# Sums of squares and inverse roots in column and row groups of the TensorE array

## The chip, the cores and the metric

The kernel runs on one core of one Trainium2 chip. The metric is the device time of one execution in microseconds, as the median of several runs. A profiled execution, taken apart from those runs, gives the trace.

The engines are TensorE (PE in the profile; PEld is its loading of the stationary operand), VectorE (DVE), ScalarE (ACT), GpSimd (POOL) and SyncE (SP), which issues the transfers. Each works through its own list of instructions and waits for others at semaphores.

## The reference, cut to what matters

A trunk of two layers runs over a prompt of 512 tokens and over 8 sample sequences of 8 tokens each (576 tokens together, width 1024). Layer 0 is even, layer 1 odd; each layer is a feed-forward, a mixer and a second feed-forward. The change concerns the even layer alone: the sums of squares with which heads are normalised.

```python
_l2n:  x * rsqrt(sum(x * x over the head) + eps)      # q and k of the delta heads (4 x 128), kk of the RWKV heads (8 x 64)
q = _l2n(_heads(q, H_A)) * (DK_A ** -0.5)
k = _l2n(_heads(k, H_A))
kk = _l2n(_heads(kb * w['k_k'][i], H_B))
...
o_a = (_rms(o_a) * w['gain_a'][i]).reshape(b, t, V_A) * jax.nn.silu(z)
...
yc = y - jnp.mean(y, -1, keepdims=True)
y = yc * lax.rsqrt(jnp.mean(jnp.square(yc), -1, keepdims=True) + GN_EPS)
y = y.reshape(b, t, V_B) * w['lnx_gain'][i] + w['lnx_bias'][i]
bonus = jnp.sum(r_h * k_h * w['r_k'][i], -1, keepdims=True) * v_h
y = (y + bonus.reshape(b, t, V_B)) * gb
```

The first three normalisations belong to the even input projection, the last two to the mixer's outputs. Features lie on partitions and tokens in columns, so a sum over a head is a sum over partitions. PE forms it by a matmul with a 0/1 matrix, ACT takes the root, DVE the reciprocal, and a second matmul spreads each head's value back over its partitions.

## The kernel before, in words

`build` chains phases: a dense chain (feed-forward and even input projection), the prompt part of the even mixer, the even tail (its sample part, with the output scaling of the prompt) together with the next dense chain, the odd mixer, and a last dense chain. Weight matmuls take fp32 values split in a high and a low part: ACT copies the high part (L173), DVE subtracts (L177), and PE makes three products (L1539, L1541, L1543).

**Even input projection.** `Stage("proj_even")` goes through 31 weight tiles (36 steps, as the first five are done in two halves). PE's list is written out in `dense_chain`: after or within the products of certain steps, counted by `even_at(n)`, stands work of `EvenGates`. `rank` (L763) makes the low-rank products, `columns` turns rows. After steps 24, 25 and 26 `sums` (L770, matmul L784) adds up squares for kk, q and k. After steps 27 to 30 `spread` 8 to 11 (L788, matmul L800) spreads the inverse roots of kk, and in and after steps 31 to 34 `spread` 0 to 7 those of q and k. The two PSUM banks of pair 3 serve all of these, one half of the tokens (288 columns) in each. A sum is eight matmuls (four tiles, two halves), all into partitions 0 to 7 of the bank, with a window of eight columns of `packs`; those of q and k accumulate in one set. A spread is two matmuls with an 8x128 selection. Around them stand `squares` (L838) and `root` (L851) on ACT, `inverse` (L898), `key` (L912 to L919) and `unit` (L903) on DVE. `spread` i waits for DVE's use of spread i - 1; spread 0 waits for `unit11`, that is `key(3)`. `constants` (L725 to L748) on POOL makes the windows and the selections.

**Even tail.** `even_tail` has one list of steps for each engine (`even_tail_orders`, L2869). A PE step takes bank number (position modulo 8) and first waits for whoever empties that bank eight steps earlier (`even_tail_release`, L2888). PE's matmuls all go through `mm` (L3033), but for those of `TokenRoots`. `sums` (L2824, matmul L2829) makes 16 matmuls of 128 columns, four chunks of tokens and four tiles, into partitions 0 to 31 of one bank: `suma` for the delta heads, `var` for the RWKV heads. `root` (L2840) on ACT and `invert` (L2847) on DVE follow. `broadcast` (L2852, matmul L2855) fills one bank for one tile with four matmuls of 32 rows: `spa0` to `spa3` and `spy0` to `spy3`. On PE `spread_y(t)` (L3067) sets `spy`t and a gate product `gate`t one behind the other; `spread_y(2)` and `spread_y(3)` stand behind the sample part's mean and the products of the delta state. `sample_sums` (L2835) and `sample_broadcast` (L2861) do the same for the 64 sample tokens.

On DVE `normed_a` (L3344) uses `spa`, four products (L3439) make the delta output, L3443 spreads U over sequences, and `output_y(t)` (L3350, L3354, L3357) uses `spy`t and `gate`t. `delta_state` (L3364) adds the state products, L3458 centres the sample part of y, L3476 to L3485 make its output, and L3490 belongs to the RWKV state. POOL makes `TokenRoots.constants` (L2807 to L2819), the decayed states (L3003) and products over sequences (L2986). SP loads states at the start, the next weights after `RY`, and stores the delta state in two halves after `S1b` and `S3b`.

`of_delta` (L3145, matmul at L3151 through L3033) is a job of the tail that the change leaves alone. It writes four groups of 32 partitions in turn:

```python
for t in range(2):
    for j in range(NSEQ // 2):
        for g in range(2):
            for a in range(2):
                last = mm(b[64 * g + 32 * a:64 * g + 32 * a + 32, t * P:(t + 1) * P],
                          own(v, 2 * t + g, a, j), S4[:, 2 * t + g, 4 * a + j], start=j == 0,
                          stop=j == NSEQ // 2 - 1)
```

The output projection starts with DVE: it adds a state part (L3490) and splits the eight tiles of the mixer's output (L177), and PE's first products wait for each split tile.

Of the kernel before, what the change touches and what calls it, by code (L numbers as in the profile page):

```python
# [17 lines left out]
P = 128  # L18
D = 1024
# [674 lines left out]
class EvenGates:  # L694
# [3 lines left out]
    def __init__(self, k, s, stage, mod):  # L698
# [6 lines left out]
        self.roots = [k.square[0:8], k.arena[0:8, 6 * D + T:6 * D + 2 * T]]  # L705
# [19 lines left out]
    def constants(self, pool):  # L725
        k, of_qk, of_kk = self.k, spreads_of_qk(self.k), spreads_of_kk(self.k)
        for pack in self.packs:
            pool.memset(pack, 0.0).then_inc(self.filled, 1)
        pool.memset(of_qk, 1.0).then_inc(self.filled, 1)
        pool.memset(of_kk, -1.0).then_inc(self.filled, 1)  # L730
        pool.memset(self.resets, 1.0).then_inc(self.filled, 1)
        pool.wait_ge(self.filled, 5)
        pool.memset(self.packs[0][:, 31:32], 1.0).then_inc(self.shaped, 1)
        pool.wait_ge(self.shaped, 1)
        pool.memset(self.packs[1][0:64, 30:31], 1.0).then_inc(self.shaped, 1)
        pool.wait_ge(self.shaped, 2)
# [4 lines left out]
        pool.wait_ge(self.shaped, 4)  # L741
        pool.affine_select(out=of_qk, in_=of_qk, compare_op=ALU.is_equal, fill=0.0, base=0,
                           pattern=[[-1, 8], [0, P]], channel_multiplier=1).then_inc(self.shaped, 1)
        for half in range(2):
            pool.wait_ge(self.shaped, 5 + half)
            v = of_kk[:, :, 64 * half:64 * half + 64]
            pool.affine_select(out=v, in_=v, compare_op=ALU.is_equal, fill=0.0, base=-half,
                               pattern=[[-2, 4], [0, 64]], channel_multiplier=1).then_inc(self.shaped, 1)  # L748
# [17 lines left out]

    def finished_count(self, tile):
        return self.order.index(tile) + 1

    def sums(self, pe, g):  # L770
        k = self.k
        of_kk = g == 2
        if of_kk:
            pe.wait_ge(self.shaped, 7)
# [12 lines left out]

    def spread(self, pe, i):  # L788
# [9 lines left out]
        matrix = spreads_of_kk(self.k)[:, i - 8] if of_kk else spreads_of_qk(self.k)[:, i]  # L798
        for a in range(2):
            last = pe.matmul(self.k.psum_pair(3)[:, a, 0:HALF], matrix, self.roots[of_kk][:, a * HALF:(a + 1) * HALF],  # L800
                             start=True, stop=True)
# [47 lines left out]
    def root(self, act, of_kk):  # L849
        act.wait_ge(*self.q.after("pe", "sums2" if of_kk else "sums1"))  # L850
        act.activation(self.roots[of_kk].rearrange("p (a t) -> p a t", a=2), two_halves(self.k.psum_pair(3), HALF)[0:8],  # L851
                       ACT.Sqrt, bias=self.k.eps[0:8, 0:1]).then_inc(*self.q.did("act", f"root{of_kk}"))
# [124 lines left out]
def spreads_of_qk(k):  # L977
    return k.arena[0:8, LOW:LOW + 8 * T].rearrange("p (i t) -> p i t", t=T)[:, :, 300:300 + P]

def spreads_of_kk(k):
    return k.arena[0:8, LOW + 4 * T:LOW + 8 * T].rearrange("p (i t) -> p i t", t=T)[:, :, 428:428 + P]
# [1811 lines left out]
class TokenRoots:  # L2794

    def __init__(self, k, s, take):
        self.units, self.sample_units = 8 * NCH, 8
        self.spread = take(4 * NCH * P)[0:self.units]
        self.pack = {x: take(64) for x in "ay"}  # L2800
        self.roots = {x: take(P)[0:self.units] for x in "ay"}
        self.inverses = {x: take(P)[0:self.units] for x in "ay"}
# [4 lines left out]
    def constants(self, pool):  # L2807
# [5 lines left out]
        for i in range(2):  # L2813
# [3 lines left out]
        v = self.spread.rearrange("p (u i) -> p u i", i=64)  # L2817
        pool.affine_select(out=v, in_=v, compare_op=ALU.is_equal, fill=0.0, base=0,
                           pattern=[[-1, self.units], [0, 64]], channel_multiplier=1).then_inc(self.ready, 1)  # L2819
# [4 lines left out]
    def sums(self, pe, x, bank, tile):  # L2824
        pe.wait_ge(self.ready, 1)
# [13 lines left out]
    def root(self, act, x, bank, eps, scale):  # L2839
        return act.activation(self.roots[x], bank[0:self.units, 0:P], ACT.Sqrt, bias=eps[0:self.units], scale=scale)  # L2840
# [11 lines left out]
    def broadcast(self, pe, x, bank, t):  # L2852
        for c in range(NCH):
            i = 4 * c + t
            last = pe.matmul(bank[:, c * P:(c + 1) * P], self.spread[:, i * P:(i + 1) * P], self.inverses[x],  # L2855
                             start=True, stop=True)
# [12 lines left out]
def even_tail_orders():  # L2869
# [37 lines left out]
def even_tail(k, shared, early, prompt_stored, stored):  # L2907
# [44 lines left out]
    with own_semaphores(nc, shared):  # L2952
# [9 lines left out]
        with own_block(nc, shared) as block:  # L2962
# [55 lines left out]
            def _(pe):  # L3018
# [43 lines left out]
                def spread_a(t):  # L3062
                    pe.wait_ge(*after("dve", "inva"))
                    b = claim(f"spa{t}")
                    done(f"spa{t}", roots.broadcast(pe, "a", b, t))

                def spread_y(t):  # L3067
                    pe.wait_ge(*after("dve", "invy"))
                    b = claim(f"spy{t}")
                    done(f"spy{t}", roots.broadcast(pe, "y", b, t))  # L3070
# [113 lines left out]
                spread_a(0)  # L3184
                spread_a(1)
                spread_a(2)
                spread_a(3)
# [49 lines left out]
                spread_y(2)  # L3237
# [3 lines left out]
                spread_y(3)  # L3241
# [81 lines left out]
            def _(dve):  # L3323
# [136 lines left out]
                output_y(2)  # L3460
                dve.wait_ge(*after("act", "roota_s"))
# [3 lines left out]
                output_y(3)  # L3465
# [989 lines left out]
```

## Time and profile before

| | |
|---|---|
| median of 3 runs | 2619.78 us (2615.86 to 2620.95) |
| profiled execution, its own time | 2625.72 us |
| its span in the trace | 2624.0 us |
| mean granted clock of PE | 0.979 |
| PE busy | 2519.7 us, 96% |
| DVE busy | 1606.0 us, 61% |
| ACT busy | 1053.8 us, 40% |
| POOL busy | 656.3 us, 25% |
| even input projection, steps with the gates | about 560 to 717 us |
| even tail | 927.6 to 1003.6 us |

### The profile page before, as it was taken

Reading aid. Unit: us, or ns where it says so; the run is one execution under the profiler, and the core shown is the slowest. Engines: PE = TensorE matmul, PEld = TensorE weight load, DVE = VectorE, ACT = ScalarE, POOL = GpSimd, SP = SyncE. Lnnn points to the kernel's source line nnn. Section 1 sums busy time; section 2 is a strip of 40 time slices with the busy share of each in tenths; the row PEclk is TensorE's granted clock in tenths of the full one; section 3 lists DMA queues with packets and bytes.
Section 4 is the critical chain, followed back from the end, with each engine's and each line's share of the span. In section 5 each row is a group of like instructions: output and inputs, shape, how many; then the busy total and the mean of one; then the engine's idle time right before and its main releaser. Section 6 shows DMA issues by size and latency. Waiting matters only on the chain. (4 is left out here: it accounts for less than half of the span.)

```text
span 2624.0 us, 52845 instructions
## 1 busy us (share of the span) xinstructions
PE 2519.7 (96%) x22912; PEld 2369.2 (90%) x22912; DVE 1606.0 (61%) x2302; ACT 1053.8 (40%) x1544; POOL 656.3 (25%) x504
## 2 busy tenths in 40 slices
PE   6999999999988899999999999999999779999998
PEld 4999999898877778999999999999989669999997
DVE  5678725665465556777843687852744366677825
ACT  4444514455244422544532544432432333444523
POOL 0455201000020032265500065500100312355301
PEclk8999999999989999999999999999999879999999
DMA  6232455741100024222265322255651222222324
GB/s 241 104 122 97 151 194 166 257 146 57 35 3 3 3 81 152 73 95 91 95 214 168 122 81 97 97 184 178 233 203 65 77 69 97 67 95 95 101 83 131
DMA packets 82991, 303.32 MB, mean 116 GB/s; under 512 B 9392, under 2 KB 17088, under 8 KB 81352
## 3 DMA queue, kind: packets, MB, share of 16 engines
q1 hardware_dynamic: 82760, 299.95, 34.2%
q8 instruction: 181, 2.97, 0.5%
q14 instruction: 50, 0.41, 0.0%
HBM read 289.16 MB, written 10.76 MB: 114 GB/s over the span
## 5 line engine op out<-in xcount | busy, mean ns | idle before, releaser
L177 DVE TENSOR_TENSOR weights_r<-work,weights_r 128x1024 fp32r<-128x1024 f32 (+2 forms) x284 | 359.5, 1266 | 260.6 <-ACT weights_r L173 260.5
L173 ACT ACTIVATE weights_r<-work 128x1024 fp32r<-128x1024 f32 (+2 forms) x284 | 272.8, 961 | 440.4 <-PE banks L1441 222.6
L1422 POOL TENSOR_TENSOR rows<-rows,consts 128x288 f32<-128x288 f32 (+3 forms) x64 | 82.0, 1281 | 701.3 <-ACT consts L1686 701.3
L1541 PE MATMUL banks<-low_r,weights_r 128*128 128x288 f32 (+1 forms) x968 | 230.1, 298 | 0.0
L1440 PE MATMUL banks<-big_r,weights_r 128*128 128x288 f32 x768 | 227.1, 296 | 0.0
L1441 PE MATMUL banks<-h_r,weights_r 128*128 128x288 f32 x768 | 226.7, 295 | 0.0
L1439 PE MATMUL banks<-h_r,weights_r 128*128 128x288 f32 x768 | 226.5, 295 | 0.0
L1541 PE MATMUL banks<-big_r,weights_r 128*128 128x288 f32 (+2 forms) x864 | 217.0, 298 | 0.0
L177 DVE TENSOR_TENSOR ring_r<-work,ring_r 128x1024 fp32r<-128x1024 f32 (+1 forms) x109 | 145.0, 1330 | 114.4 <-ACT ring_r L173 114.4
L1539 PE MATMUL banks<-h_r,weights_r 128*128 128x288 f32 (+1 forms) x824 | 205.2, 307 | 5.8 <-DVE big_r L439 5.8
L1543 PE MATMUL banks<-h_r,weights_r 128*128 128x288 f32 (+1 forms) x824 | 198.7, 299 | 0.0
L1539 PE MATMUL banks<-low_r,weights_r 128*128 128x288 f32 (+2 forms) x752 | 188.5, 301 | 6.9 <-DVE low_r L177 6.8
L173 ACT ACTIVATE ring_r<-work 128x1024 fp32r<-128x1024 f32 (+1 forms) x109 | 105.2, 965 | 201.6 <-PE banks L1543 101.7
L1543 PE MATMUL banks<-low_r,weights_r 128*128 128x288 f32 (+2 forms) x752 | 185.3, 297 | 0.0
L1439 PE MATMUL banks<-low_r,weights_r 128*128 128x288 f32 x576 | 170.1, 295 | 0.0
L1440 PE MATMUL banks<-low_r,weights_r 128*128 128x288 f32 x576 | 169.9, 295 | 0.0
L1441 PE MATMUL banks<-low_r,weights_r 128*128 128x288 f32 x576 | 169.4, 294 | 0.0
L1539 PEld LDWEIGHTS banks<-h_r,weights_r 128*128 128x128 f32 x824 | 140.3, 190 | 26.7 <-issue 10.1
L1541 PEld LDWEIGHTS banks<-low_r,weights_r 128*128 128x128 f32 x968 | 163.8, 189 | 0.0
L1541 PEld LDWEIGHTS banks<-big_r,weights_r 128*128 128x128 f32 x864 | 150.6, 191 | 0.4
L1539 PEld LDWEIGHTS banks<-low_r,weights_r 128*128 128x128 f32 x752 | 129.1, 190 | 18.8 <-issue 9.6
L1441 PEld LDWEIGHTS banks<-h_r,weights_r 128*128 128x128 f32 x768 | 144.9, 189 | 0.0
(585 smaller groups left out, 7044.3 us busy)
## 6 DMA issues: line engine op xcount, KB each, us to landing
work<-w_ff_dram SPq DMA_DIRECT2D x117, 512.0 KB, 3.4
h<-w_mod_dram SPq DMA_DIRECT2D x48, 768.0 KB, 5.3
consts<-w_ff_dram SPq DMA_DIRECT2D x59, 512.0 KB, 3.4
work<-w_down_dram SPq DMA_DIRECT2D x55, 512.0 KB, 3.6
big_buf<-w_mod_dram SPq DMA_DIRECT2D x24, 768.0 KB, 5.9
consts<-w_down_dram SPq DMA_DIRECT2D x33, 512.0 KB, 3.6
work<-w_down_dram SPq DMA_DIRECT2D x33, 384.0 KB, 3.4
work<-w_mod_first_dram SPq DMA_DIRECT2D x24, 512.0 KB, 12.1
```

Source lines behind the costliest of these rows:

```text
L173: return act.activation(high, raw, ACT.Copy)
L177: return engine.tensor_tensor(low, raw, high.bitcast(F32), ALU.subtract)
L1422: pool.tensor_tensor(k.rows[:, c], k.rows[:, c], k.square[:, c], ALU.add).then_inc(added, 1)
L1439: pe.matmul(out, low[:, w], x_high, start=j == 0, stop=False)
L1440: pe.matmul(out, high[:, w], x_low, start=False, stop=False)
L1441: last = pe.matmul(out, high[:, w], x_high, start=False, stop=j == KT // 2 - 1)
L1539: pe.matmul(out[a], low[:, w], x[a][0], start=begins, stop=False)
L1541: pe.matmul(out[a], high[:, w], x[a][1], start=False, stop=False)
L1543: last = pe.matmul(out[a], high[:, w], x[a][0], start=False, stop=closes)
```

## The change

In the projection the sum of tile i and half a goes to the 32 partitions 32 * ((i + 2a) % 4), so eight matmuls use all four column groups, each with a window of 32 columns. Roots and reciprocals are taken on 128 partitions. `spread` takes its 32 rows of the roots and of the selection, so its two halves lie in two different row groups, and write two banks as before. In the tail `sums` puts tile t into column group t, and `broadcasts` makes all four tiles' matmuls in turn, tile t from row group t into a bank of its own. All four `spy` stand together ahead of the four gate products, and the last `output_y` ahead of the state sums. POOL makes the selections in pieces of 32 partitions.

```diff
@@ EvenGates.__init__, constants
-        self.roots = [k.square[0:8], k.arena[0:8, 6 * D + T:6 * D + 2 * T]]
+        self.roots = [k.square, k.arena[:, 6 * D + T:6 * D + 2 * T]]
...
+        for j in range(4):
+            rows = slice(32 * j, 32 * j + 32)
+            pool.wait_ge(self.shaped, 4 + 2 * j)
+            pool.affine_select(out=of_qk[rows], in_=of_qk[rows], compare_op=ALU.is_equal, fill=0.0, base=0,
+                               pattern=[[-1, 2], [0, P]], channel_multiplier=1).then_inc(self.shaped, 1)
+            pool.wait_ge(self.shaped, 5 + 2 * j)
+            v = of_kk[rows].rearrange("p (e i) -> p e i", e=2)
+            pool.affine_select(out=v, in_=v, compare_op=ALU.is_equal, fill=0.0, base=0,
+                               pattern=[[-1, 2], [0, 64]], channel_multiplier=1).then_inc(self.shaped, 1)
+        pool.wait_ge(self.shaped, 12)
...
+    def root_rows(self, i, a):
+        at = 32 * ((i + 2 * a) % 4)
+        return slice(at, at + 32)
@@ EvenGates.sums
-        per_tile = 2 if of_kk else 1
-        for i in range(4):
-            j = i if of_kk else 4 * g + i
-            at = 32 - per_tile * (j + 1)
-            for a in range(2):
-                last = pe.matmul(k.psum_pair(3)[0:8, a, 0:HALF], self.packs[of_kk][:, at:at + 8],
-                                 self.part(i)[:, a * HALF:(a + 1) * HALF], start=j == 0, stop=j == (3 if of_kk else 7))
+        at = 30 if of_kk else 31 - g
+        for a in range(2):
+            for i in range(4):
+                rows = self.root_rows(i, a)
+                last = pe.matmul(k.psum_pair(3)[rows, a, 0:HALF], self.packs[of_kk][:, at:at + 32],
+                                 self.part(i)[:, a * HALF:(a + 1) * HALF], start=g != 1, stop=g != 0)
@@ EvenGates.spread
+            rows = self.root_rows(i % 4, a)
+            last = pe.matmul(self.k.psum_pair(3)[:, a, 0:HALF], matrix[rows], self.roots[of_kk][rows, a * HALF:(a + 1) * HALF],
                              start=True, stop=True)
@@ TokenRoots
-        self.spread = take(4 * NCH * P)[0:self.units]
+        self.spread = take(NCH * P)
...
+        for t in range(4):
+            if t:
+                pool.wait_ge(self.ready, t)
+            v = self.spread[32 * t:32 * t + 32].rearrange("p (u i) -> p u i", i=64)
+            pool.affine_select(out=v, in_=v, compare_op=ALU.is_equal, fill=0.0, base=0,
+                               pattern=[[-1, 2 * NCH], [0, 64]], channel_multiplier=1).then_inc(self.ready, 1)
...
-                i = 4 * c + t
-                last = pe.matmul(bank[0:self.units, 0:P], self.window(x, i, self.units), tile(t)[:, c * P:(c + 1) * P],
-                                 start=i == 0, stop=i == 4 * NCH - 1)
+                last = pe.matmul(bank[32 * t:32 * t + 32, 0:P], self.window(x, c, 32), tile(t)[:, c * P:(c + 1) * P],
+                                 start=c == 0, stop=c == NCH - 1)
...
+    def broadcasts(self, pe, x, banks):
+        last = [None] * 4
         for c in range(NCH):
+            for t in range(4):
+                rows = slice(32 * t, 32 * t + 32)
+                last[t] = pe.matmul(banks[t][:, c * P:(c + 1) * P], self.spread[rows, c * P:(c + 1) * P],
+                                    self.inverses[x][rows], start=True, stop=True)
@@ even_tail, PE
+                def spread_roots(x):
+                    pe.wait_ge(*after("dve", f"inv{x}"))
+                    b = [claim(f"sp{x}{t}") for t in range(4)]
+                    for t, last in enumerate(roots.broadcasts(pe, x, b)):
+                        done(f"sp{x}{t}", last)
...
                 done("ry", last)
+                spread_roots("y")
                 pe.wait_ge(loaded, 16)
-                spread_y(0)
-                spread_y(1)
+                for t in range(4):
+                    gate(t)
                 pe.wait_ge(*after("dve", "RY"))
...
-                spread_y(2)
                 pe.wait_ge(*after("dve", "Uw"))
                 delta_state(0)
                 delta_state(1)
-                spread_y(3)
@@ even_tail, DVE
                 output_y(2)
+                output_y(3)
                 dve.wait_ge(*after("act", "roota_s"))
                 roots.sample_invert(dve, "a").then_inc(*did("inva_s"))
                 delta_state(0)
                 delta_state(1)
-                output_y(3)
```

## Rows read from the trace of the kernel before

**Rows 1.** The page, part 1: busy us, share of the span, instructions.
```profile
PE 2519.7 (96%) x22912; PEld 2369.2 (90%) x22912; DVE 1606.0 (61%) x2302; ACT 1053.8 (40%) x1544; POOL 656.3 (25%) x504
```

**Rows 2.** Stretch, length, busy PE, PEld, DVE, ACT, POOL (count); granted clock; DMA.
```profile
611.00:715.00 104.00, 104.00 (x644) 87.57 (x643) 49.39 (x68) 34.13 (x49) 0.00 (x0) 1.00 0.15 48
964.96:998.47 33.51, 33.51 (x266) 24.86 (x266) 28.01 (x44) 4.79 (x11) 10.59 (x10) 0.90 0.36 146
966.50:973.30 6.80, 6.80 (x48) 5.96 (x48) 5.62 (x8) 0.77 (x2) 4.44 (x4) 0.50 0.00 0
720.70:731.00 10.30, 7.71 (x128) 7.14 (x128) 8.08 (x16) 5.62 (x10) 2.46 (x7) 0.50 0.01 2
```

**Rows 3.** Timeline of PE at a sum: start us, us, what.
```profile
615.37 4.05 PE L784 MATMUL banks<-big_buf,work 128*8 128x288 f32 x16
```

**Rows 4.** Timeline of PE at a spread.
```profile
647.74 1.23 PE L800 MATMUL banks<-work 8*128 8x288 f32 x4
```

**Rows 5.** Instructions of L784 and L800: records, ns min/median/max, first and last start.
```profile
L784 PE MATMUL banks<-big_buf,work x48: 406/406/410, 615.4 to 640.6; 128*8 128x288 f32 x48
...
L800 PE MATMUL banks<-consts,work x32: 401/401/505, 676.3 to 709.8; 8*128 8x288 f32 x32
...
L800 PE MATMUL banks<-work x16: 401/401/505, 647.7 to 672.5; 8*128 8x288 f32 x16
```

**Rows 6.** Timeline of PE in the tail: sum, `of_delta`, spreads, delta state.
```profile
943.45 3.68 PE L2829 MATMUL banks<-big_buf,work 128*32 128x128 f32 x32
...
951.57 1.95 PE L3033 MATMUL banks<-work 128*32 128x128 f32 x64
...
963.77 4.73 PE L2855 MATMUL banks<-work 32*128 32x128 f32 x32
...
979.05 1.15 PE L2855 MATMUL banks<-work 32*128 32x128 f32 x8
...
986.85 1.99 PE L3033 MATMUL banks<-work 64*128 64x512 f32 x8
```

**Rows 7.** Timeline of DVE in the tail; in brackets the idle time before.
```profile
964.96 1.64 DVE L3344 SCALAR_TENSOR_TENSOR big_buf<-banks,params,big_buf 128x512 f32<-128x512 f32 x2 [0.39 <-PE banks L2855]
...
968.53 0.75 DVE L3344 SCALAR_TENSOR_TENSOR big_buf<-banks,params,big_buf 128x512 f32<-128x512 f32 x1 [0.96 <-PE banks L2855]
969.20 3.50 DVE L3439 TENSOR_TENSOR big_buf<-big_buf 128x512 f32<-128x512 f32 x4
972.62 2.35 DVE L3443 TENSOR_TENSOR work<-work,consts 128x1024 f32<-128x1024 f32 x2
975.88 0.94 DVE L2847 RECIPROCAL work<-work 32x128 f32<-32x128 f32 x1 [0.92 <-ACT work L2840]
...
979.17 0.42 DVE L3454 COPY h<-banks 128x256 f32<-128x256 f32 x1 [1.12 <-PE banks L3033]
...
981.10 1.24 DVE L3354 TENSOR_TENSOR h<-h,big_buf 128x512 f32<-128x512 f32 x1
...
983.83 0.69 DVE L3354 TENSOR_TENSOR h<-h,big_buf 128x512 f32<-128x512 f32 x1
```

**Rows 8.** Timelines at spread 0 of the projection: DVE's key, PE's spread.
```profile
674.54 0.81 DVE L912 SCALAR_TENSOR_TENSOR work<-big_buf,params,banks 128x576 f32<-128x576 f32 x1
...
676.30 1.23 PE L800 MATMUL banks<-consts,work 8*128 8x288 f32 x4
```

**Rows 9.** Timelines at the head of the tail: POOL, DVE, PE.
```profile
930.16 2.11 POOL L2818 TENSOR_SCALAR_AFFINE_SELECT work<-work 32x2048 f32<-32x2048 f32 x1
...
930.31 2.10 DVE L3375 TENSOR_TENSOR work<-work,consts 128x128 f32<-128x128 f32 x1
...
939.45 1.12 PE L3033 MATMUL banks<-h,consts 128*128 128x512 f32 x2 [1.55 <-DVE work L3407]
```

**Rows 10.** Timeline of PE at the output projection and after the input projection.
```profile
1007.78 0.53 PE L1539 MATMUL banks<-low_r,weights_r 128*128 128x288 f32 x2 [0.48 <-DVE low_r L177]
...
721.02 2.04 PE L2346 MATMUL banks<-rows,consts 4*128 4x128 f32 x8 [3.99 <-PEq L991]
```

More of the change, by code:

```diff
@@ L740, in constants @@
         pool.memset(self.resets[:, TP:T].rearrange("p (c i) -> p c i", i=TS)[:, :, 0:1], 0.0).then_inc(self.shaped, 1)
[L741 to L748, printed above, removed]
+        for j in range(4):
[8 more added lines that the diff above has]
+        pool.wait_ge(self.shaped, 12)
     def rank(self, pe, name, i):
@@ L773, in sums @@
         if of_kk:
-            pe.wait_ge(self.shaped, 7)
+            pe.wait_ge(self.shaped, 12)
             pe.wait_ge(*self.q.after("act", "sig_r3"))
@@ L797, in spread @@
             pe.wait_ge(*self.q.after("dve", f"unit{i - 1}"))
-        matrix = spreads_of_kk(self.k)[:, i - 8] if of_kk else spreads_of_qk(self.k)[:, i]
+        matrix = spreads_of_kk(self.k) if of_kk else spreads_of_qk(self.k)[:, i // 4]
         for a in range(2):
-            last = pe.matmul(self.k.psum_pair(3)[:, a, 0:HALF], matrix, self.roots[of_kk][:, a * HALF:(a + 1) * HALF],
+            rows = self.root_rows(i % 4, a)
+            last = pe.matmul(self.k.psum_pair(3)[:, a, 0:HALF], matrix[rows], self.roots[of_kk][rows, a * HALF:(a + 1) * HALF],
                              start=True, stop=True)
@@ L850, in root @@
         act.wait_ge(*self.q.after("pe", "sums2" if of_kk else "sums1"))
-        act.activation(self.roots[of_kk].rearrange("p (a t) -> p a t", a=2), two_halves(self.k.psum_pair(3), HALF)[0:8],
-                       ACT.Sqrt, bias=self.k.eps[0:8, 0:1]).then_inc(*self.q.did("act", f"root{of_kk}"))
+        act.activation(self.roots[of_kk].rearrange("p (a t) -> p a t", a=2), two_halves(self.k.psum_pair(3), HALF),
+                       ACT.Sqrt, bias=self.k.eps[:, 0:1]).then_inc(*self.q.did("act", f"root{of_kk}"))
     def soft(self, act, part):
@@ L977, in spreads_of_qk @@
 def spreads_of_qk(k):
-    return k.arena[0:8, LOW:LOW + 8 * T].rearrange("p (i t) -> p i t", t=T)[:, :, 300:300 + P]
+    return k.arena[:, LOW:LOW + 2 * T].rearrange("p (i t) -> p i t", t=T)[:, :, 300:300 + P]
 def spreads_of_kk(k):
-    return k.arena[0:8, LOW + 4 * T:LOW + 8 * T].rearrange("p (i t) -> p i t", t=T)[:, :, 428:428 + P]
+    return k.arena[:, LOW + 4 * T + 428:LOW + 4 * T + 428 + P]
 @contextmanager
@@ L2797, in __init__ @@
     def __init__(self, k, s, take):
-        self.units, self.sample_units = 8 * NCH, 8
-        self.spread = take(4 * NCH * P)[0:self.units]
+        self.spread = take(NCH * P)
         self.pack = {x: take(64) for x in "ay"}
-        self.roots = {x: take(P)[0:self.units] for x in "ay"}
-        self.inverses = {x: take(P)[0:self.units] for x in "ay"}
+        self.roots = {x: take(P) for x in "ay"}
+        self.inverses = {x: take(P) for x in "ay"}
+        self.sample_units = 8
         self.sample_roots = {x: take(64)[0:self.sample_units] for x in "ay"}
@@ L2816, in constants @@
         pool.wait_ge(self.filled, 6)
-        v = self.spread.rearrange("p (u i) -> p u i", i=64)
-        pool.affine_select(out=v, in_=v, compare_op=ALU.is_equal, fill=0.0, base=0,
-                           pattern=[[-1, self.units], [0, 64]], channel_multiplier=1).then_inc(self.ready, 1)
+        for t in range(4):
[4 more added lines that the diff above has]
+                               pattern=[[-1, 2 * NCH], [0, 64]], channel_multiplier=1).then_inc(self.ready, 1)
+        pool.wait_ge(self.ready, 4)
     def window(self, x, i, units):
@@ L2824, in sums @@
     def sums(self, pe, x, bank, tile):
-        pe.wait_ge(self.ready, 1)
+        pe.wait_ge(self.ready, 4)
         for c in range(NCH):
             for t in range(4):
-                i = 4 * c + t
-                last = pe.matmul(bank[0:self.units, 0:P], self.window(x, i, self.units), tile(t)[:, c * P:(c + 1) * P],
-                                 start=i == 0, stop=i == 4 * NCH - 1)
+                last = pe.matmul(bank[32 * t:32 * t + 32, 0:P], self.window(x, c, 32), tile(t)[:, c * P:(c + 1) * P],
+                                 start=c == 0, stop=c == NCH - 1)
         return last
@@ L2839, in root @@
     def root(self, act, x, bank, eps, scale):
-        return act.activation(self.roots[x], bank[0:self.units, 0:P], ACT.Sqrt, bias=eps[0:self.units], scale=scale)
+        return act.activation(self.roots[x], bank[:, 0:P], ACT.Sqrt, bias=eps, scale=scale)
     def sample_root(self, act, x, bank, eps, scale):
@@ L3060, in bonus_of, with gate @@
                     done(f"bonus{t}", mm(b, k.mask("block64"), bonus_p(t)))
[L3062 to L3070, printed above, removed]
+                def spread_roots(x):
[3 more added lines that the diff above has]
+                        done(f"sp{x}{t}", last)
+                def gate(t):
                     b = claim(f"gate{t}")
@@ L3183, in _ @@
                 bonus_of(3)
[L3184 to L3187, printed above, removed]
+                spread_roots("a")
                 pe.wait_ge(*after("dve", "P2"))
```

4 lines of the change are left out of this document (removed), and 6 rows, old and new, of tables (dve, pe).

## The prediction

> **What bounds the kernel now.** I read the page first: TensorE (PE) is busy 96% of the span [rows 1]. Such a share covers stages with different limits, so I then took busy time by stretches for the two places that the change touches. From 611 to 715 us, the part of the even input projection where the gates are worked out, PE is busy in all of the 104 us at the full granted clock; VectorE (DVE) has 49 us of work there and ScalarE (ACT) 34 [rows 2]. What PE is given there to do is the time. In the even tail (the sample part of the even mixer, 927 to 1004 us) the lead changes hands. From DVE's first use of the spread roots at 964.96 to the end of its last output at 998.47 PE is busy in all of the 33.5 us and DVE in 28.0 [rows 2]; DVE's timeline shows waits of 0.96 and 1.12 us for PE [rows 7]. PE leads, but DVE follows close behind. One stretch there has half the clock, 966.5 to 973.3 [rows 2].
>
> **Part 1: sums in the projection.** Each of three groups is eight fp32 matmuls, and the trace shows two records for each. In one group of columns they follow one another: 16 records in 4.05 us [rows 3]. One record lasts 406 ns [rows 5] and they overlap, so the step is (4.05 - 0.41) / 15 = 0.243 us. Afterwards the eight matmuls lie on four column groups, two each, so the queue is four records deep: 12 steps x 0.243 = 2.9 us less per group, **8.7 us** for three. Can four column groups run at once? The tail's own `of_delta` does it: 64 records of 32 columns take 1.95 us, against 3.68 us for 32 records of the same shape in the tail's sum on one group [rows 6]. That is 0.030 against 0.115 us a record, four at a time with nothing lost.
>
> **Part 2: spreading in the projection.** Twelve insertions (32 + 16 records, four each [rows 5]) of 1.23 us [rows 4]. Now the two halves take different row groups and different banks, so two records deep instead of four, with the step of part 1, as the columns are the same 288: 2 x 0.243 = 0.48 us each, **5.8 us** for twelve. Two row groups with a load of 128 columns each also stand in the trace: eight records of 64 rows and 512 columns for two heads take 1.99 us [rows 6]; by the step of part 1 (0.243 x 512 / 288 = 0.43 us) they would need 3.5 one after another. The bounds for both parts are nothing (groups that don't overlap) and the full 14.5 us. I take the full sum, since the nearest rows show full overlap.
>
> What covers the rest of this stage: roots and reciprocals keep their length, as they now work on 128 partitions with the same 576 elements in each. The tightest hand-off is spread 0, in the middle of a weight tile: it waits for the key scaling, which ends at 674.54 + 0.81 = 675.35, and PE arrives at 676.30 [rows 8]. The spread ahead of it is 0.48 us shorter, so 0.95 us of slack becomes 0.47 and nothing is late. GpSimd's (POOL's) eight smaller selections replace three more than 100 us before they are needed: nothing. No DMA moves in this stage; SP's waits follow the products.
>
> **Part 3: the tail.** The sum for the delta heads: 32 records in one group become four queues of eight, (3.68 - 0.27) / 31 x 24 = 2.65 us less [rows 6]. PE leads here, so all that follows up to the spreading starts 2.65 us earlier. Spreading for the delta heads: four steps of eight records become one step with four row groups into four banks. Eight records on one row group last 1.15 us [rows 6], so all four banks are ready together near 962.3, and DVE's first use moves from 964.96 to about 962.4, 2.6 us earlier. Four row groups at once appear in no row: the bounds are one at a time (4 x 1.15 less the overlap, some 4 us) and four at a time (1.15 us). I take four, by the two row groups and the four column groups above.
>
> From there DVE becomes the bound. PE took 10.6 us from the end of the first spreading (963.77 + 4.73, less the overlap, 968.4) to the second at 979.05 [rows 6]; the second sum is 2.65 us shorter and the half clock until 973.3 takes 2.4 of it, so 5.6 us remain and PE gets there near 968. The reciprocal that it waits for ends at 962.4 + 3.0 + 3.5 + 2.35 + 0.94 = 972.2: four scalings of 0.75, the products, U spread over sequences, the reciprocal itself [rows 7]. So the second short sum brings nothing more: PE waits 4 us. DVE's list from 964.96 to 998.47 contains 5.5 us without work [rows 2]. I leave 0.8 us for its many short hand-offs to itself, and 0.8 us more, since four gate products (1.1 us each) now stand ahead of the mean of the sample part, which DVE needs after the second output: 3.9 us go. One product that POOL's work stretched (1.24 us against 0.69 for the next of its kind [rows 7]) no longer meets it: 0.6 less. Sum: 2.6 + 3.9 + 0.6 = **7.1 us**. `outy3` ahead of the state sums costs nothing in the sum, as the same work is only reordered; behind it wait the second half of the first state product on PE and SP's store of the first two heads, which still has 9 us until its consumer. GpSimd's products of U's follow the short sum and are earlier.
>
> At the head of the tail POOL's fill and selection shrink from 2048 to 512 elements per partition, the selection in four pieces. DVE's addition of 128 elements lasts 2.10 us while the one selection runs [rows 9]; PE later waits 1.55 us for DVE [rows 9]. About **0.7 us** comes back, between 0 and 1.5.
>
> The end of the tail carries over: the first products of the output projection wait for DVE's splits (0.48 us at 1007.78 [rows 10]), so DVE's shift is the shift of what follows.
>
> **The clock.** PE's new 4 us wait is of the kind that the trace shows ahead of the half clock: after 3.99 us without work PE starts at 721.02 within a stretch at 1.2 GHz of 10.3 us [rows 2, 10]. The old stretch from 966.5 (it followed spreading on one row group, not a pause) should go. I charge the new wait with 3.4 us at half clock: 1.7 us of lost work, of which DVE hides 0.3: **1.4 us**; between 0 and 4.
>
> **Sum.** 14.5 + 7.1 + 0.7 - 1.4 = 20.9 us. The profiled execution took 2625.72 us (span 2624.0), 5.9 above the median of the runs, 2619.78; it becomes 2604.8, and the median, by the same difference, **2599 us**.
>
> The Trainium skill, "TensorE: Matmul & The Clock Gate", Part 3 (Packing small matmuls), gives 3.07 times for four row groups. By that each spreading in the tail would take 4 / 3.07 = 1.3 us, an estimate from that page, and the sum would fall by some 0.3 us.
>
> **Rivals.** (1) Matmuls start in the order of the program, so the second record of one can only overlap the first of the next: two at a time. Sums then save 1.7 us each (5.1), spreadings 0.24 (2.9), and the tail 4.2 instead of 7.1, with the clock and head terms as above: 12 us, 2608. Against it speaks `of_delta`, in the same order of groups, with 64 records in 1.95 us; two at a time would be 3.5 [rows 6]. The Trainium skill, the same page and section, says that matmuls start and end strictly in program order. Chance 0.10: by that rule the time is this rival's; the trace's row disagrees with it.
> (2) Row groups of 32 don't overlap, column groups do: 8.7 from the projection and 2.5 in the tail, 11 us, 2609. For: no row has 32-row groups together. Chance 0.06.
> (3) Nothing overlaps, and the change doesn't do what it says: 2620. Against it stand both rows used above. Chance 0.05.
> (4) Slower: after the wait at the second spreading the clock stays at 1.2 GHz. Each us of it costs half a us where PE leads. To eat up 22 us it would have to last some 45 us, through the output projection; at 54 us the time would be 2625. The longest stretch after a pause in the middle of the program is 10.3 us [rows 2]. Chance 0.03.
>
> **How the numbers follow.** The forecast has 0.76, with its own range of 2593 to 2605 (no clock loss and the runs' low end, 3.9 below the median; or 4 us of clock loss and weaker row groups). Rivals 1 and 2 end near 2608 and 2609, so the range is 2593 to 2609, with about 0.85 to 0.9 inside. A measurement here tells about 0.2% (5.2 us) from no change: faster 0.92 (forecast, 1, 2), same 0.05 (rival 3), slower 0.03.
>
> **What would show it.** Right: sums of 16 records in about 1.1 us, spreads of four in 0.75; in the tail 32 records in 1.1 us for each of the four big steps; PE idle for 3 to 5 us ahead of the second spreading with DVE unbroken; 611 to 715 us shortened by 14.5. Wrong: if 16 records take 2.3 us (rival 1), if spreads keep 1.2 us (rival 2), if DVE waits for PE after 972 because of a long half clock, or if POOL's selections hold DVE up anew.

## The result and the profile after

Five runs of the changed kernel have a median of 2611.44 us (2607.78 to 2613.72), against 2619.93 for the kernel before: a ratio of 0.9965, 95% interval 0.9954 to 0.9976. That is 8.5 us less, where 20.9 were forecast (2599, range 2593 to 2609). The profiled execution has a span of 2607.1 us and took 2608.86.

**Where the time went.** The same places in both profiled executions, in us:

| place | before | after | shift |
|---|---|---|---|
| first sum of the projection | 615.37 | 613.63 | -1.7 |
| last spreading product of the projection | 709.8 | 693.7 | -16.1 |
| first product of the tail | 927.68 | 909.82 | -17.9 |
| DVE's first use of the spread roots | 964.96 | 944.42 | -20.5 |
| DVE adds the first RWKV state (RS0) | 998.53 | 983.56 | -15.0 |
| end of the span | 2624.0 | 2607.1 | -16.9 |

The projection gave 14.4 us. The tail gained 2.7 up to the first use of the roots (20.54 less 17.86) and lost 5.6 behind it. The 1.7 us at the start are chance: a stretch at half clock stands there in every profiled execution, here of 13.7 us instead of 17.1. Another 1.8 us came between projection and tail and 1.9 behind the tail; the traces show no step of the change that would cause them. The 2.7 are uncertain too: over the same piece, with the tail unchanged, `before` took 37.3 us and `proj_alone` (below) 39.7.

The timeline of PE in the projection, after (start us, us, what), answers to [rows 3, 4, 8]:
```profile
613.63 1.18 PE L789 MATMUL banks<-big_buf,work 128*32 128x288 f32 x16
...
637.39 0.76 PE L806 MATMUL banks<-work 32*128 32x288 f32 x4
...
664.04 0.76 PE L806 MATMUL banks<-consts,work 32*128 32x288 f32 x4
```
The timeline of DVE there, the key's scaling ahead of spread 0:
```profile
662.76 0.81 DVE L918 SCALAR_TENSOR_TENSOR work<-big_buf,params,banks 128x576 f32<-128x576 f32 x1
```
A sum of 16 records takes 1.18 us for 4.05, a spreading of four 0.76 for 1.23. The key's scaling ends at 663.57 and PE's spread 0 starts at 664.04: 0.47 us of slack are left, as reckoned.

The timeline of PE in the tail, after; in brackets the idle time ahead and what ended it [rows 6]:
```profile
925.12 1.08 PE L2838 MATMUL banks<-big_buf,work 128*32 128x128 f32 x32
...
943.23 1.17 PE L2866 MATMUL banks<-work 32*128 32x128 f32 x32
...
945.38 1.08 PE L2838 MATMUL banks<-h,work 128*32 128x128 f32 x32
...
954.80 2.09 PE L2866 MATMUL banks<-work 32*128 32x128 f32 x32 [4.67 <-DVE work L2856]
956.82 5.17 PE L3044 MATMUL banks<-big_buf 128*128 128x512 f32 x8
...
964.09 1.09 PE L3044 MATMUL banks<-work 64*128 64x512 f32 x2 [0.72 <-DVE h L3355]
966.17 3.37 PE L3044 MATMUL banks<-work 64*128 64x512 f32 x6 [0.99 <-DVE h L3355]
969.47 1.96 PE L2872 MATMUL banks<-work 8*128 8x64 f32 x8
```
Both sums and the first spreading are as short as forecast (1.08 and 1.17 us; 3.68 and 4.73 before). Then PE waits 4.67 us for the reciprocal and does the second spreading in 2.09 us; further on it waits 0.72 and 0.99 us until DVE frees banks for the state products, and the small products behind take twice their time. Busy time by stretches, after (length; busy us and count of PE, PEld, DVE, ACT, POOL; granted clock; DMA share, GB/s), shows why [rows 2]:
```profile
611.00:699.10 88.10, 88.10 (x633) 78.83 (x632) 48.38 (x68) 32.22 (x47) 0.00 (x0) 1.00 0.18 56
944.42:984.24 39.82, 33.43 (x244) 20.42 (x246) 29.93 (x46) 8.64 (x17) 11.11 (x10) 0.70 0.39 152
953.00:959.80 6.80, 5.00 (x36) 3.23 (x37) 5.49 (x9) 0.42 (x1) 4.70 (x5) 0.50 0.45 162
966.60:983.70 17.10, 17.10 (x56) 9.18 (x54) 9.60 (x19) 3.49 (x6) 0.00 (x0) 0.50 0.39 154
```
Two stretches have half the clock (1.2 GHz): 6.8 us that begin inside the long wait, and 17.1 us that begin 0.4 us after the second of the two short ones. In the second PE is busy throughout and DVE for 9.6 us. DVE's timeline shows the same from its side [rows 7]:
```profile
944.42 2.73 DVE L3349 SCALAR_TENSOR_TENSOR big_buf<-banks,params,big_buf 128x512 f32<-128x512 f32 x4 [0.39 <-PE banks L2866]
947.06 4.55 DVE L3444 TENSOR_TENSOR big_buf<-big_buf 128x512 f32<-128x512 f32 x4
951.53 2.35 DVE L3448 TENSOR_TENSOR work<-work,consts 128x1024 f32<-128x1024 f32 x2
953.81 0.94 DVE L2856 RECIPROCAL work<-work 128x128 f32<-128x128 f32 x1
...
956.91 0.75 DVE L3355 SCALAR_TENSOR_TENSOR h<-h,params,banks 128x512 f32<-128x512 f32 x1 [1.16 <-PE banks L2866]
957.77 1.50 DVE L3359 TENSOR_TENSOR h<-h,big_buf 128x512 f32<-128x512 f32 x1
...
971.48 0.48 DVE L3472 SCALAR_TENSOR_TENSOR big_buf<-banks,params,big_buf 128x256 f32<-128x256 f32 x1 [1.06 <-PE banks L2872]
...
983.56 0.69 DVE L3495 TENSOR_TENSOR work<-work,banks 128x512 f32<-128x512 f32 x1 [3.12 <-PE banks L3044]
```
DVE, once it has started at 944.42, has no wait until the second spreading, as forecast. From 970 on it waits for PE again and again, at last 3.12 us for the first RWKV state. From the first use of the roots to the end of RS0 it takes 39.8 us, against 34.3 before.

### The profile page after: what moved, and what is told of

Read it like the earlier page. It is cut to its first block and busy times, and to the rows that moved or that the text cites. A ratio compares the mean times of both kernels' runs of the same rounds, so it can differ in the third digit from the quotient of the medians.

```text
span 2607.1 us, 52851 instructions
## 1 busy us (share of the span) xinstructions
PE 2498.2 (96%) x22912; PEld 2351.1 (90%) x22912; DVE 1604.1 (62%) x2302; ACT 1053.7 (40%) x1544; POOL 658.1 (25%) x512
```

## The experiments

All ratios are to the kernel before on the same chip, with 95% intervals. "Low" is time at the granted clock 0.5 between DVE's first use of the spread roots and the end of RS0 ("roots to RS0") in the profiled execution. So the last two columns come from one execution of each kernel, the medians from 4 to 12.

| kernel | median us | ratio (interval) | roots to RS0, us | low, us |
|---|---|---|---|---|
| changed | 2611.44 | 0.9965 (0.9954-0.9976) | 39.8 | 23.9 |
| proj_alone | 2605.99 | 0.9942 (0.9930-0.9954) | 31.1 | 0 |
| tail_alone | 2623.38 | 1.0007 (0.9999-1.0016) | 39.7 | 23.9 |
| filled_wait | 2607.05 | 0.9948 (0.9935-0.9961) | 35.0 | 10.2 |
| filled_second | 2602.54 | 0.9930 (0.9917-0.9942) | 32.3 | 6.8 |
| filled_both | 2599.39 | 0.9921 (0.9907-0.9934) | 30.6 | 0 |
| thin_fill | 2599.78 | 0.9920 (0.9907-0.9932) | 31.9 | 3.4 |
| gates_between | 2603.00 | 0.9930 (0.9918-0.9943) | 33.9 | 10.2 |
| sums_only | 2607.37 | 0.9948 (0.9935-0.9960) | 38.4 | 17.1 |
| inv_early | 2599.19 | 0.9918 (0.9905-0.9930) | 31.2 | 6.8 |
| copies_early | 2608.48 | 0.9950 (0.9938-0.9963) | 39.5 | 23.9 |
| inv_between | 2608.07 | 0.9944 (0.9930-0.9958) | 38.0 | 20.5 |
| ny_first | 2599.68 | 0.9920 (0.9907-0.9934) | 33.0 | 13.7 |

**The parts alone.** `proj_alone` has the diff's hunks for `EvenGates` and its two helper functions, `tail_alone` the hunks for `TokenRoots` and `even_tail`.

> Only the projection's part of the change; the tail as before. Theory (the projection gives what was reckoned, and the tail of the changed kernel gives part of it back through stretches at half clock): 611 to 715 us shorter by 14 to 14.5, the time 14 us below the kernel before (about 2606), so below the changed kernel too. Rival 1 (the projection's gain is lost again in the blocks behind it, as its end moves the clock's stretches): 8 to 9 us below before, the whole of what the change gives. Rival 2 (the 1.7 us that the profile of after shows ahead of 611 belong to the change): the first 600 us are shorter by 1.7 us here too.

> Only the tail's part of the change; the projection as before. Theory: DVE's first use of the spread roots comes 2 to 2.5 us earlier, but from there to the end of the first added state (RS0) DVE takes 38 to 41 us against 34.3 of before, as PE runs at half clock after its wait of 4 to 5 us for the reciprocal: the time is 2 to 6 us above the kernel before. Rival (the low clock of the one profile of after was chance, the tail gains what was reckoned): DVE takes 29 to 31 us, the time is 5 to 7 us below before.

The projection's part alone is 15 us faster, so it alone is faster than the whole change. The tail's part alone gains nothing (2.5 us above before by the medians, and the interval includes 1). Its profile repeats stretches of 6.8 and 17.1 us at half clock behind waits of 4.59, 0.72 and 0.99 us, so they were no chance of one execution:
```profile
969.50:976.30 6.80, 5.22 (x36) 3.31 (x37) 5.50 (x10) 0.42 (x1) 4.92 (x5) 0.50 0.53 195
983.10:1000.20 17.10, 17.10 (x56) 9.12 (x54) 9.70 (x19) 3.71 (x7) 0.00 (x0) 0.50 0.40 154
```
Ten of its twelve runs took 2622.1 to 2626.3 us at a mean granted clock of 0.974 to 0.977; the two at 0.979 took 2614.0 and 2617.6. The 1.7 us ahead of 611 are chance: at the start `proj_alone` has 13.7 us of half clock, like the changed kernel, but `sums_only` (below), with the same projection, has 17.1, as before. The old tail in the profile of `proj_alone`, by stretches and on PE's timeline:
```profile
950.43:981.50 31.07, 31.06 (x270) 22.51 (x270) 28.78 (x45) 5.57 (x12) 10.13 (x10) 1.00 0.41 167
```
```profile
949.24 3.83 PE L2861 MATMUL banks<-work 32*128 32x128 f32 x32
...
954.05 3.68 PE L2835 MATMUL banks<-h,work 128*32 128x128 f32 x32
```
With no half clock the old order takes 31.1 us from roots to RS0, not the 34.3 on which the forecast was built. PE has no gap there: the longer second sum and the spreadings one by one fill its time until DVE is ready.

**Filling the waits with useless products.** Products go into banks that PE has claimed already; they are overwritten later.
```diff
+ b = [claim(f"sp{x}{t}") for t in range(4)]
+ if x == "y":
+     pe.wait_ge(loaded, 16)
+     for t in range(4):
+         mm(b[t], w2[:, t * P:(t + 1) * P], big_p(G_B))
  pe.wait_ge(*after("dve", f"inv{x}"))
- b = [claim(f"sp{x}{t}") for t in range(4)]
```
This is `filled_wait`. `filled_second` has, instead,
```diff
  b = claim("suma_s")
+ for t in range(3):
+     mm(b, w2[:, t * P:(t + 1) * P], big_p(G_B))
  done("suma_s", roots.sample_sums(pe, "a", b, sq_a_s))
```
`filled_both` has both, and `thin_fill` puts four products of 64 columns in the place of each added one of 512: half the columns (not a quarter, as its expectation has it), in about the same time (3.79 us for the first filler, 3.70 with 512).

> The changed kernel, and PE does four more products of 128 x 512 (about 4.2 us at full clock) into the four banks of the second spreading ahead of its wait for the reciprocal; they are overwritten. Theory (the wait of 4.7 us brings the clock down, and the low clock feeds itself): neither the stretch near 953 nor the long one near 966 to 984 appears, the second spreading takes 1.1 us instead of 2.1, DVE takes 31 to 34 us from the first use of the roots to RS0 instead of 39.8: 5 to 8 us below the changed kernel. Rival 1 (the thin products behind it, of 64 and 8 rows with no product of 128 rows between them, keep the clock down by themselves): the stretch near 953 goes, the one from 966 stays: 1 to 2 us below. Rival 2 (the new order's waits for banks cost the time, not the clock): no change beyond 1 us.

> The changed kernel with the second filler alone: three products of 128 x 512 ahead of the sample part's sum, about 3.3 us of PE; the wait of 4.7 us ahead of the second spreading stays. Theory 1 (the long stretch follows PE's waits for banks and the thin products there, not the wait for the reciprocal): the stretch of 6.8 us near 953 stays, the one of 17.1 us shrinks to 7 us or less, the time falls by 6 to 9 us, to 2602 to 2605. Theory 2 (the first wait is the root, and the clock stays low once it fell): both stay, the added 3.3 us lengthen the tail: 2611 or more.

> As filled_wait (PE's wait for the reciprocal filled with four products that are overwritten), and three more products of 128 x 512 into the bank of the sample part's sum ahead of it, where PE otherwise waits for banks (1.59 and 0.55 us in filled_wait). Theory (waits bring the clock down): the stretch at half clock of 10.2 us from 965.7 goes as well, DVE takes 31 to 32 us from the first use of the roots to RS0 (35.0 in filled_wait, 39.8 in the changed kernel): 2 to 3 us below filled_wait, near 2604. Rival (thin products do it): the stretch stays, and the added products lengthen the tail by 0 to 2 us: 2607 to 2609.

> As filled_both, but the added products have 64 columns instead of 512, four for each one, so that PE is busy about as long with a quarter of the moving columns (16 products ahead of the second spreading, 12 ahead of the sample part's sum). Theory A (idle PE brings the clock down, so any work in the waits holds it): as filled_both, no stretch at half clock between 945 and 980, 2598 to 2601. Theory B (it is the columns that PE works through that count, and short thin products count little): the stretches come back nearly as in the changed kernel, 2606 to 2612.

More work made the kernel faster. By the ratios, against the changed kernel, the first filler gives 4.5 us (the two intervals overlap), the second 9.2, both 11.5. Busy time by stretches: `filled_both` has no half clock from roots to RS0; of `filled_second`, roots to RS0 and its one stretch:
```profile
943.60:974.23 30.63, 29.47 (x260) 17.42 (x262) 29.63 (x45) 5.69 (x12) 11.16 (x10) 1.00 0.42 169
```
```profile
944.78:977.09 32.31, 27.38 (x252) 17.75 (x254) 29.66 (x45) 5.69 (x12) 11.29 (x10) 0.89 0.40 160
953.60:960.40 6.80, 5.06 (x36) 3.29 (x37) 5.49 (x9) 0.42 (x1) 4.75 (x5) 0.50 0.51 187
```
So here the stretch behind the long wait costs little (2.3 us between `filled_second` and `filled_both`; DVE has work, and PE time to spare), and the one behind the two short waits costs most, since PE then leads. It comes without the first too: `filled_wait` has no stretch near 953, but one of 10.2 us from 965.7, behind a wait of 1.59 us, so its theory held in half:
```profile
965.16 1.54 PE L3044 MATMUL banks<-work 64*128 64x512 f32 x2 [1.59 <-DVE h L3359]
967.25 3.78 PE L3044 MATMUL banks<-work 64*128 64x512 f32 x6 [0.55 <-DVE h L3359]
```
Products of 64 columns do as well as those of 512 by the ratios (0.9920 and 0.9921), though 3.4 us of half clock remain from 956.3, behind a wait of 1.44 us. Nor do the small products by themselves bring the clock down: in `filled_both` the same chain, from the sample part's sum at 962.2 to RS0, runs at full clock:
```profile
965.86 1.10 PE L2872 MATMUL banks<-work 8*128 8x64 f32 x8
```
The Trainium skill, "TensorE: Matmul & The Clock Gate", section "A second HAM failure mode: psum-queue depth-cycling", describes a kernel in which short idle times between groups of matmuls that cycle through PSUM banks make the clock swing between its two levels; the waits of 0.72 and 0.99 us for banks ahead of 17.1 us at half clock agree, but in `inv_early` (below) the same two waits are not followed by half clock.

**The order undone.** `gates_between` puts gates between the thin products (of 64 and 8 rows) again (the diff shows PE's and DVE's lists of steps; the code follows them):
```diff
- "gate0", "gate1", "gate2", "gate3", "mean_s", "suma_s", "s0a", "s0b", "s1a", "s1b"
+ "gate0", "gate1", "mean_s", "suma_s", "gate2", "s0a", "s0b", "gate3", "s1a", "s1b"
- "ny3", "aff3", "outy3", "inva_s", "S0a", "S0b", "S1a", "S1b"
+ "ny3", "aff3", "inva_s", "S0a", "S0b", "outy3", "S1a", "S1b"
```
`sums_only` keeps the projection and the tail's sums as changed and takes the old order with one spreading at a time, from its own row group:
```diff
- spread_roots("y")
- for t in range(4):
-     gate(t)
+ spread_y(0)
+ spread_y(1)
```

> The changed kernel with the gate products spread again between the thin products behind the second spreading: two ahead of the mean of the sample part, one ahead of the first state products, one between the two states; DVE's outy3 stands between the two states. Theory (a wait of PE brings the clock down, and more waits behind it keep it down): the wait of 4.7 us ahead of the second spreading and the stretch of 6.8 us at half clock there stay; the second, long stretch goes only as far as PE's waits for banks of 0.7 and 1.0 us go: 0 to 3 us below the changed kernel. Rival 1 (thin products with no product of 128 rows between them bring the clock down): the second stretch shrinks from 17.1 to 7 us or less, and the time falls by 4 to 7 us, whatever waits remain. Rival 2 (the order of the gates plays no part): within 1 us.

> The projection as changed; in the tail the sums in four column groups as changed, but spreading one tile at a time from its own row group, in the old order among gates and state products. Theory (the tail loses by the wait that four spreadings at once bring, not by the parts that became shorter): no wait over 1 us ahead of the second spreading, DVE's first use of the roots 2 to 2.7 us earlier than with the projection's part alone, and the time 2 to 5 us below that kernel: 2601 to 2604. Rival (shorter sums alone already turn PE's lead into waits and bring a stretch at half clock): 2606 or more.

`gates_between` is 9 us below the changed kernel: the wait of 4.76 us and its 6.8 us of half clock stay, but behind it PE waits only once more (0.99 us, for the bank of a gate), and the second stretch is 3.4 us long. That is what rival 1 said, and more; its reason (thin products by themselves) falls with `filled_both`, and what is left is that the gates stand where PE would idle:
```profile
966.34 1.12 PE L3044 MATMUL banks<-big_buf 128*128 128x512 f32 x2 [0.99 <-DVE h L3357]
```
`sums_only` is no better than the projection alone (0.9948 and 0.9942). Its rival held: the short sums by themselves make PE early. It starts the second spreading at 956.19, right behind the end of DVE's reciprocal at 956.09. PE's timeline and the stretch in which this wait lies:
```profile
956.19 2.04 PE L2864 MATMUL banks<-work 32*128 32x128 f32 x8 [3.59 <-issue]
```
```profile
955.00:972.10 17.10, 15.91 (x50) 10.39 (x52) 10.14 (x17) 1.14 (x3) 5.06 (x5) 0.50 0.51 200
```
Here a single stretch begins inside the long wait itself and lasts 17.1 us, with no further wait of PE in it; roots to RS0 takes 38.4 us against 31.1 in `proj_alone`. So a long wait ahead of the second spreading is not cheap in every order.

**Taking the wait away by DVE's order.** `inv_early` moves one instruction (the list of steps is shown):
```diff
- "na0", "na1", "na2", "na3"] + each("outa") + ["Uw", "invy", "bv_s"
+ "na0", "na1", "na2", "na3", "invy"] + each("outa") + ["Uw", "bv_s"
```
`copies_early` also moves `bv_s`, `O_0`, `O_1` and `RY` behind `outa1` (SP's loads of the next weights and of x, which waited for `RY`, then wait for `Uw`); `inv_between` is that with the gates as in `gates_between`; `ny_first` further makes `ny0` to `ny3` right behind `Uw`, and `outa2` and `outa3` last.

> The changed kernel with DVE's reciprocal for the second spreading moved ahead of the four products of outa and of Uw, right behind the fourth scaling; nothing added. Theory (the wait is the cause): PE no longer waits ahead of the second spreading (950), no stretch at half clock from 953, DVE is unbroken until the first output and takes 31 to 34 us from the first use of the roots to RS0: 5 to 8 us below the changed kernel, 2603 to 2606. Rival 1 (thin products keep the clock down): a long stretch at half clock still comes after 960, DVE waits for PE there, 2 to 4 us below. Rival 2 (PE, now early, waits as long for banks that DVE frees, and the clock falls there): as rival 1, but with idle PE ahead of the stretch.

> As inv_early, and DVE's product and three copies that free the banks of the gates (bv_s, O_0, O_1, RY) also move, behind the second outa. In inv_early PE waited 3.46 us for these banks ahead of the gates, ran the gates at half clock (6.4 us for 3.7) and DVE waited 2.0 us for the mean behind them. Theory: no PE wait over 1 us and no stretch at half clock near 948, the gates in 3.7 us, DVE unbroken: 2 to 3 us below inv_early, 2596 to 2597. Rival (PE only waits later, for the banks that the outputs free, and the clock falls there): the same time as inv_early or above, 2598 to 2602.

> As copies_early (2608), with the gates spread between the thin products as in gates_between. Theory: PE has a dense product wherever banks come free, no stretch over 7 us: 2597 to 2601, as good as inv_early or better. Rival: the waits for banks (6.3 us in copies_early) stay in sum and the clock falls as there: 2605 to 2609.

> As inv_between, and DVE makes all four scalings by the spread roots of the second spreading (ny0 to ny3) right behind Uw, so that four banks come free at once, and outa2 and outa3 last. Theory (waits for banks under DVE's lead bring the clock down): PE's waits behind the second spreading fall below 3 us in sum, DVE takes 30 to 31 us from the first use of the roots to RS0: 2594 to 2598, the best of all. Rival (DVE leads, so PE has to idle some 8 us wherever that lies, and the clock falls there): 2600 to 2608.

`inv_early` has the lowest median (within the intervals of `filled_both`, `thin_fill` and `ny_first`). It is 12 us below the changed kernel, where 5 to 8 were expected, and not for the reason given: PE no longer waits ahead of the second spreading, but 3.46 us behind it for the gates' banks, and a stretch of 6.8 us begins in that wait:
```profile
946.64 1.17 PE L2866 MATMUL banks<-work 32*128 32x128 f32 x32
951.28 6.43 PE L3044 MATMUL banks<-big_buf 128*128 128x512 f32 x8 [3.46 <-DVE big_buf L3454]
```
DVE has work meanwhile, and the second stretch does not come, although the waits of 0.72 and 0.99 us are there still. `copies_early` takes that wait away, and the theory fell (2608.48 where it said 2596 to 2597, and the rival at most 2602):
```profile
958.28 1.07 PE L3044 MATMUL banks<-h,consts 128*128 128x64 f32 x8 [3.72 <-DVE h L3355]
960.46 1.01 PE L2844 MATMUL banks<-big_buf,work 128*8 128x64 f32 x8 [1.11 <-DVE h L3355]
962.97 5.87 PE L3044 MATMUL banks<-work 64*128 64x512 f32 x8 [1.50 <-DVE h L3355]
```
The wait comes later (3.72 us, then 1.11 and 1.50), and 23.9 us at half clock lie where DVE needs PE. `inv_between` has a wait of 3.92 us and two of 0.20 and 0.37 there, 20.5 us low and the time that its rival gave. `ny_first` spreads the waits (at most 1.23 us, 3.2 in sum), still has 13.7 us low in the chain of small products and equals `inv_early`, between theory and rival; roots to RS0 takes 33.0 us, not the 30 to 31 of the theory. So where DVE leads, PE has idle time to place, and its place matters: `inv_early`, with its longest wait ahead of the gates, is 7 to 8 us faster than `inv_between` and `copies_early`, which have their longest wait later, ahead of the small products or among them. It is a tendency of these runs and no rule, as `ny_first` and `sums_only` show.

## Why the prediction was wrong, step by step

- **Projection: right.** 14.4 us between the first sum and the last spreading in the profiles and 15 us in the runs of that part alone, for 14.5. Two at a time (rival 1) would be 2.3 us a sum; 1.18 was measured: four queues side by side, each four records deep. The Trainium skill, "TensorE: Matmul & The Clock Gate", Part 3 (Packing small matmuls), says that matmuls start and end strictly in program order; to read that as two at a time was the rival's own step, and 1.18 us denies it.
- **Tail, lengths: right.** Four row groups at once take 1.17 us against 3.83 one after another at the same clock (949.24 in `proj_alone`): 3.3 times, where the Trainium skill, the same page and part, gives 3.07. Rivals 2 and 3 are out.
- **Head of the tail: about as said, for one of its reasons.** PE goes from its first product to the first sum in 15.3 us, for 15.8 before: 0.5 us for the 0.7 forecast, though `proj_alone`, with the old selection, takes 17.3, so that the size is open. DVE's addition of 128 elements ends after 0.62 us, not 2.10, and PE later waits 0.96 us for 1.55 [rows 9]. But POOL's selection in four pieces takes 3.21 us, for 2.11 in one, and while it runs two of DVE's products take 0.86 and 0.87 us, for 0.41: the last sign of being wrong came in part.
- **DVE's list: the wait right, the gain mis-sized.** PE waited 4.67 us (4 forecast) and DVE had no gap until then. But the 5.5 us of idle DVE, of which 3.9 were to go, were read from an execution that had 6.8 us of half clock in that very place; `proj_alone`, without it, has 2.3 (31.07 less 28.78). At full clock the old order takes 31.07 us from roots to RS0 and the new one 30.63 (`filled_both`): 0.4 us, not the 4.5 forecast for DVE's list and POOL. The 0.6 of POOL did not come: the product that was to be free of POOL's work takes 1.50 us (957.77), for 1.24 before, and the four `outa` take 4.55 us for 3.50 [rows 7].
- **The clock: the step that failed.** The term was 1.4 us (0 to 4), for one stretch of 3.4 us behind the wait for the reciprocal. There were 6.8 and 17.1 us, and filling the idle times gives back 11.5 us. The 17.1 us follow waits of 0.72 and 0.99 us of the first state product for banks that DVE frees. The forecast named that its second half waits there, and costed it at nothing, as the same work was only reordered. Rival 4 comes nearest, but the clock did not stay low behind the wait for the reciprocal: it rose at 959.8 and fell again at 966.6 behind the short waits, and the second stretch comes without the first (`filled_wait`). It lasted 24 us in all instead of 54 and cost most where the small products at half clock put PE back in the lead. Two readings could have warned. Rival 4 took 10.3 us for the longest stretch after a pause; the trace of before has a longer one, of over 13 us from 2103.2 on, where a wait of only 1.20 us ends:
```profile
2103.19 0.69 PE L3787 MATMUL banks<-base,big_buf 128*128 128x128 f32 x2 [1.20 <-ACT work L3961]
```
```profile
2103.20:2116.40 13.20, 10.69 (x50) 8.26 (x52) 6.04 (x19) 1.74 (x5) 0.00 (x0) 0.50 0.00 1
```
And the old stretch from 966.5 was put down to spreading on one row group; `proj_alone` has the same spreading and no half clock there.
- **From profile to median.** The forecast for the profiled execution was 2604.8 and it took 2608.86; the shift of 5.9 us to the median did not carry over, as the changed kernel's profile lies 2.6 below its own median. The stretch at 966.5 may be part of the 5.9 (34.3 us from roots to RS0 with it, 31.1 without); what the 5.9 was stays open.

Without the clock term the forecast was 22.3 us. `filled_both`, with seven useless products and no half clock from roots to RS0, gains 20.7 by its ratio; the changed kernel gains 9.2 by its own. So of 11.7 us forecast and not gained the clock's term accounts for 10.1 (11.5 less 1.4) and the other terms for some 1.6, each with an uncertainty of some 4 us from the intervals; the 4.1 that DVE's list and POOL lack in the profiles agree with the 1.6 only within that. That `inv_early` and `filled_both` run at the forecast 2599 is in part luck: the tail's lengths gave less than was reckoned, and `inv_early` still has 6.8 us of half clock. Why a stretch ends when it does, and why `inv_early` escapes the second one with the same short waits as the changed kernel, is not settled.

## What to carry to other kernels

When an edit makes PE early in a stage where another engine is close behind, price the idle time by where it will lie and by what PE has to do next, not by its length alone: filling 1.7 us of idling ahead of a chain of small dependent products gave 9 us here, while in `inv_early` the same two waits cost nothing that shows. So try the order, as no rule from these runs foretells it. Put the gain to use by moving the consumer's input earlier (one reciprocal moved up gave 12 us), or keep useful work in that gap, and check which bank release or copy is waited for next. Before reckoning from a profile, see whether a half-clock stretch lies in the very stage, and what the stage takes without it.

## What was not expected of the hardware

- Seven products whose results are thrown away made the kernel 11.5 us faster, and it hardly mattered whether they had 512 columns (0.9921) or were four times as many of 64 (0.9920).
- PE was busy in all of 17.1 us with small products and stayed at 1.2 GHz through them; the same chain of products runs at full clock in `filled_both`.
- Four row groups of 32 rows into four banks, and four column groups of four records each, ran side by side: 1.17 us for 32 records of 128 columns, 1.18 for 16 of 288.
